# Gate-up bias behind each down product, row-group scatter, and the last two down weights loaded last in pieces

## What was changed

- In the loop the bias product (`gate_up_bias`) moves from before the activation's transposes to behind the down product; the selecting column exists twice.
- Each expert's rows are scattered by themselves. `y2` is now 128 x 512: columns 0 to 511 of the 64 rows on partitions 0 to 63, columns 512 to 1023 on partitions 64 to 127. `st`, the transposed one-hot weights, holds its 64 rows on both halves of the partitions, so a column half's product uses 64 rows of the array, and the other half's the other 64. The transposes of `wp` and the copy to `st` are done for each expert.
- In the last pair both experts' gate-up weights are loaded first, then the two down weights in pieces (three and five); the last goes to slots 0 and 1. TensorE does both gate-up products, then the two down products by pieces, with the last activation's transposes and a scatter between the pieces.
- At the end two squares of 1024 columns replace four of 512; VectorE multiplies by the gain while the root is taken, then ScalarE scales the first 128 tokens and VectorE the others.

```diff
-LAST_PARTS = [(0, 0), (1, 0), (0, 1), (1, 1)]
+LAST_PIECES = [((0, 4), (4, 6), (6, 8)), ((0, 2), (2, 4), (4, 6), (6, 7), (7, 8))]
...
+            def last_down(p):
+
+                for n, (first, end) in enumerate(LAST_PIECES[p]):
+                    j = first // 4
+                    if p == 0:
+                        sp.wait_ge(down_used, 4 * ahead_of_final + 2 + j + 1)
+                    else:
+                        sp.wait_ge(up_used, 2 * UP_SLOTS * final + j + 1)
+                    cols = slice(D * (first - 4 * j), D * (end - 4 * j))
+                    rows_of = w_down[0, (2 * final + p) % E, 4 * P * j:4 * P * j + 4 * P, :]
+                    src = rows_of.rearrange("(p k) n -> p (k n)", k=4)[:, cols]
+                    dst = expert[UP_SLOTS + j if p == 0 else j]
+                    sp.dma_start(dst[:, cols], src).then_inc(piece_landed[p][n], 16)
+
+            rest_of_next(2 * ahead_of_final, 0)
             for p in range(2):
-                rest_of_next(2 * ahead_of_final + p, p)
                 first_of_second(2 * ahead_of_final + p, p, True)
-            rest_of_next(2 * final, 0)
+            for p in range(2):
+                last_down(p)
...
+            def scatter(weights, end):
+
                 for t in range(T):
                     for half in range(2):
-                        pe.matmul(ps[:, 4 + 2 * t + half, :], st[:, t * P:t * P + P],
-                                  y2[:, 512 * half:512 * half + 512], start=False, stop=False,
-                                  skip_group_check=True)
+                        rows_of = slice(CAP * half, CAP * half + CAP)
+                        mm = pe.matmul(ps[:, 4 + 2 * t + half, :], weights[rows_of, t * P:t * P + P], y2[rows_of, :],
+                                       start=False, stop=end, skip_group_check=True)
...
+            def pair(m):
                 for p in range(2):
                     i = 2 * m + p
+                    up_product(i, p, m, False)
+                    pe.wait_ge(st_ready, i + 1)
                     pe.wait_ge(y_ready, i + 1)
+                    scatter(st[1 - p], False)
+                    next_tokens(i + 1)
+                    turn_act(i, 3)
+                    turn_gathered(i + 1)
 
                     pe.wait_ge(aT_ready, i + 1)
                     for q in range(F // P):
...
+                        down_rows(aT, 3, q, expert[UP_SLOTS + q // 4])
+                    gate_up_bias(i + 1, 1 - p)
...
+            up_product(2 * final, 0, final, True)
+            pe.wait_ge(st_ready, 2 * final + 1)
+            pe.wait_ge(y_ready, 2 * final + 1)
+            scatter(st[1], False)
+            next_tokens(2 * final + 1)
+            turn_act(2 * final, 3)
+            turn_gathered(2 * final + 1)
+            gate_up_bias(2 * final + 1, 1)
+            up_product(2 * final + 1, 1, final, True)
+            pe.wait_ge(aT_ready, 2 * final + 1)
+            last_down_pieces(0, 0, 1)
+            pe.wait_ge(st_ready, 2 * final + 3)
+            turn_act(2 * final + 1, 2)
+            last_down_pieces(0, 1, len(LAST_PIECES[0]))
+            pe.wait_ge(aT_ready, 2 * final + 2)
+            last_down_pieces(1, 0, 1)
+            pe.wait_ge(y_ready, 2 * final + 2)
+            scatter(st[0], False)
+            last_down_pieces(1, 1, len(LAST_PIECES[1]))
+            pe.wait_ge(last_rows, 1)
+            scatter(st[1], True)
...
+            for t in range(T):
+                act.wait_ge(last_scatter, 2 * t + 2)
...
+                act.activation(r_cu[:, 0:D], ps[:, 4 + 2 * t:6 + 2 * t, :].rearrange("p b n -> p (b n)"), ACT.Square,
+                               accum_out=stat[:, 4 + t:5 + t]).then_inc(fin_sumsq, 1)
...
+            v.wait_ge(zeroed, 2)
+            v.tensor_copy(wp.rearrange("p t (h n) -> p t h n", h=2)[:, :, :, 0:E],
+                          comb.unsqueeze(2).broadcast_to([P, T, 2, E])).then_inc(wp_ready, 1)
...
+                        v.wait_ge(down_used, 2 * i + 2)
+                        v.tensor_tensor(y2, ps[:, 3, :], g2h, ALU.mult).then_inc(y_ready, 1)
...
+            def final_gain(t):
+
+                v.wait_ge(fin_sumsq, t + 1)
+                v.tensor_tensor(x_sb[:, t, :], ps[:, 4 + 2 * t:6 + 2 * t, :].rearrange("p b n -> p (b n)"), nfb,
+                                ALU.mult).then_inc(fin_gain, 1)
```

More of the change, by code:

```diff
@@ L332, in block_kernel @@
         last_landed = [sem(f"last{n}_landed") for n in range(2 * TWICE)]
+        piece_landed = [[sem(f"last_down{p}_piece{n}_landed") for n in range(len(LAST_PIECES[p]))] for p in range(2)]
         ada_added = sem("ada_added")
@@ L619, in _ @@
                     blocks_of_second(2 * m + p, p)
+            def last_down(p):
[11 more added lines that the diff above has]
+            rest_of_next(2 * ahead_of_final, 0)
             for p in range(2):
-                rest_of_next(2 * ahead_of_final + p, p)
                 first_of_second(2 * ahead_of_final + p, p, True)
-            rest_of_next(2 * final, 0)
[L624 to L627, removed]
+            for p in range(2):
+                last_down(p)
+            for half in range(2):
+                cols = slice(512 * half, 512 * half + 512)
+                sp.wait_ge(y0_out, half + 1)
+                sp.dma_start(out_dram[0, :, cols], x_sb[:, 0, cols]).then_inc(stored, 16)
+            for half in range(2):
+                cols = slice(512 * half, 512 * half + 512)
+                sp.wait_ge(y1_out, half + 1)
+                sp.dma_start(out_dram[1, :, cols], x_sb[:, 1, cols]).then_inc(stored, 16)
             sp.wait_ge(stored, 16 * 2 * T)
@@ L1047, in _ @@
             turn_gathered(0)
-            pe.wait_ge(comb_ready, 2)
+            pe.wait_ge(wp_ready, 1)
             pe.wait_ge(routed, 1)
             for t in range(T):
[L1052 to L1058, removed]
+                mm = pe.transpose(ps[:, 3, S + t * P:S + t * P + P], wp[:, t, :], ident)
@@ L1067, in pair @@
-            def pair(m, last):
+                        rows_of = slice(CAP * half, CAP * half + CAP)
+                        mm = pe.matmul(ps[:, 4 + 2 * t + half, :], weights[rows_of, t * P:t * P + P], y2[rows_of, :],
+                                       start=False, stop=end, skip_group_check=True)
+                        if end:
+                            mm.then_inc(last_scatter, 1)
+            final = pe.value_load(last_pair[0:1, 0:1], min_val=E // 2 - 1, max_val=ROUNDS * E // 2 - 1)
@@ new lines, in up_product @@
+            def up_product(i, p, m, last):
+                pe.wait_ge(xg_ready, 2 * i + 1)
+                for k in range(KD):
+                    if k == 2:
+                        pe.wait_ge(xg_ready, 2 * i + 2)
+                        pe.wait_ge(wp_ready, i + 2)
+                        for t in range(T):
+                            mm = pe.transpose(ps[:, 2, t * P:t * P + P], wp[:, t, :], ident)
+                        mm.then_inc(wp_turned, 1)
+                    if k % 2 == 0:
+                        wait_up(pe, k // 2, m, p, last)
+                    buf = expert[slot(k // 2, p)]
+                    for j in range(2):
+                        for g in range(2):
+                            col = 2048 * (k % 2) + 1024 * g + 512 * j
+                            mm = pe.matmul(ps[CAP * g:CAP * g + CAP, j, :], xg[:, 2 * (k % 4) + k // 4, :],
+                                           buf[:, col:col + 512], start=False, stop=(k == KD - 1))
+                    if k % 2 == 1:
+                        mm.then_inc(up_used, 1)
@@ new lines, in down_rows, with turn_act @@
+            def down_rows(turned, bank, q, buf):
+                g, ch = q // 4, q % 4
+                for half in range(2):
+                    col = 1024 * ch + 512 * half
+                    mm = pe.matmul(ps[CAP * half:CAP * half + CAP, bank, :], turned[:, ch, CAP * g:CAP * g + CAP],
+                                   buf[:, col:col + 512], start=(q == 0), stop=(q == F // P - 1))
+                if ch == 3:
+                    mm.then_inc(down_used, 1)
+            def turn_act(i, bank):
+                pe.wait_ge(act_ready, i + 1)
+                for q in range(4):
+                    mm = pe.transpose(ps[:, bank, q * P:q * P + P], act_sb[:, q * P:q * P + P], ident)
+                mm.then_inc(act_turned, 1)
@@ L1069, in pair, with next_tokens @@
+            def next_tokens(i):
+                pe.wait_ge(hot_ready, i + 1)
+                pe.wait_ge(st_ready, i + 1)
+                gather()
+            def pair(m):
                 for p in range(2):
                     i = 2 * m + p
[L1071 to L1107, removed]
@@ L1109, in pair @@
-                    pe.wait_ge(act_ready, i + 1)
-                    pe.wait_ge(y_ready, i + 1)
[L1111 to L1115, removed]
+                    up_product(i, p, m, False)
+                    pe.wait_ge(st_ready, i + 1)
+                    pe.wait_ge(y_ready, i + 1)
@@ L1127, in pair @@
-                        if ch == 3:
```

(79 more changed lines are left out.)

79 lines of the change are left out of this document (35 added, 44 removed).

## What the kernel has to compute

```python
def expert_block(args):
    tok, wts, e = args
    xb = hf[tok]
    gu = jnp.dot(xb, w_gate_up[e]) + b_gate_up[e]
    glu = jnp.minimum(gu[:, ::2], SWIGLU_LIMIT)
    lin = jnp.clip(gu[:, 1::2], -SWIGLU_LIMIT, SWIGLU_LIMIT)
    act = glu * jax.nn.sigmoid(SWIGLU_ALPHA * glu) * (lin + 1.0)
    y = jnp.dot(act, w_down[e]) + b_down[e]
    return y.astype(jnp.float32) * wts[:, None]
...
x = x + g2 * moe(h, w_router, b_router, w_gate_up, b_gate_up, w_down, b_down)
return rmsnorm(x, normf_g)
```

## The kernel as it stood

| | |
|---|---|
| time, median of 3 runs | 1202.04 us (1201.13 to 1202.29) |
| the profiled execution's own time | 1202.73 us |
| its span | 1200.9 us |
| PE busy | 1148.3 us (96%) |
| PEld busy | 534.5 us (45%) |
| DVE busy | 427.1 us (36%) |
| ACT busy | 208.7 us (17%) |
| moved by DMA | 470.55 MB, mean 392 GB/s |

### Its profile

How to read it: one execution, slowest core, us unless ns; L and a number is a source line. 1 busy time by engine, 2 the same in 40 slices (tenths; PEclk the granted TensorE clock), 3 DMA queues, 4 the chain that set the end, 5 groups by cost and what they waited for, 6 DMA issues and landing times.

```text
span 1200.9 us, 14877 instructions
## 1 busy us (share of the span) xinstructions
PE 1148.3 (96%) x5981; PEld 534.5 (45%) x5981; DVE 427.1 (36%) x806; ACT 208.7 (17%) x333; POOL 21.0 (2%) x40
## 2 busy tenths in 40 slices
PE   7999999999999999999999999999999999999997
PEld 4787899984333333333333333323333333333332
DVE  4667776663233222222222222222322223222222
ACT  4346644341011010101010101010110101010001
POOL 1000010000000000000000000000000000000000
PEclk9999999999999999999999999989999999999999
DMA  9999456699999999999999999999999999999994
GB/s 337 394 359 338 167 194 240 254 387 382 393 436 427 430 434 427 431 433 427 432 433 427 432 433 427 426 429 430 428 414 434 428 430 434 428 430 433 423 428 204
DMA packets 52547, 470.55 MB, mean 392 GB/s; under 512 B 4399, under 2 KB 9980, under 8 KB 31526
## 3 DMA queue, kind: packets, MB, share of 16 engines
q1 hardware_dynamic: 50308, 467.99, 93.7%
q10 hardware_dynamic: 2210, 2.16, 0.6%
HBM read 469.08 MB, written 1.06 MB: 392 GB/s over the span
## 4 chain that ended last, share of the span: by engine, by line
PE 71%; DMA 22%; DVE 3%; ACT 2%; issue 1%; SPq 0%; ACTq 0%; DVEq 0%; POOLq 0%; POOL 0%
PE ps L1087 24%; PE ps L1125 16%; PE ps L855 14%; DMA expert<-in_w_gate_up 12%; DMA expert<-in_w_down 10%; PE ps L1061 5%; PE ps L1032 2%; PE ps L799 2%; PE ps L1013 1%; PE ps L1112 1%; ACT r_work L1329 1%; PE ps L712 1%; DVE r_v L1785 1%; PE ps L763 0%; DVE r_v L1782 0%
## 5 line engine op out<-in xcount | busy, mean ns | idle before, releaser
L1087 PE MATMUL ps<-expert,r_work 128*64 128x512 f32 x2048 | 449.8, 593 | 8.6 <-DMA expert<-in_w_gate_up 7.8
L1087 PEld LDWEIGHTS ps<-expert,r_work 128*64 128x64 f32 x2048 | 146.3, 137 | 295.2 <-issue 278.9
L1125 PE MATMUL ps<-expert,r_work 128*64 128x512 f32 x1024 | 237.4, 616 | 19.2 <-DMA expert<-in_w_down 10.8
L1776 DVE TENSOR_SCALAR r_v<-ps 128x512 f32<-128x512 f32 x32 | 22.1, 692 | 366.5 <-PE ps L1087 366.5
L1125 PEld LDWEIGHTS ps<-expert,r_work 128*64 128x64 f32 x1024 | 74.2, 141 | 160.4 <-issue 141.4
L1325 ACT ACTIVATE r_v<-r_v 128x512 f32<-128x512 f32 x32 | 20.2, 630 | 707.8 <-DVE r_v L1776 707.8
L1796 DVE TENSOR_TENSOR r_work<-ps,r_gb 64x512 f32<-64x512 f32 x64 | 44.0, 688 | 168.5 <-PE ps L1125 168.0
L1450 DVE TENSOR_TENSOR w_lo<-stage,w_hi 128x2048 fp32r<-128x2048 f32 x36 | 82.3, 2290 | 40.0 <-ACT w_hi L1183 40.0
L855 PE MATMUL ps<-x_hi,w_hi 128*128 128x256 f32 x304 | 87.3, 287 | 1.1 <-issue 1.0
L855 PE MATMUL ps<-x_lo,w_hi 128*128 128x256 f32 x304 | 86.0, 283 | 0.0
L855 PE MATMUL ps<-x_hi,w_lo 128*128 128x256 f32 x304 | 86.0, 283 | 0.0
(11 more groups left out here) (228 smaller groups left out, 878.5 us busy)
## 6 DMA issues: line engine op xcount, KB each, us to landing
expert<-in_w_gate_up SPq DMA_DIRECT2D x44, 4096.0 KB
expert<-in_w_down SPq DMA_DIRECT2D x64, 2048.0 KB, 18.5
expert<-in_w_gate_up SPq DMA_DIRECT2D x40, 2048.0 KB, 29.5
stage<-in_w_in SPq DMA_DIRECT2D x24, 1024.0 KB, 7.2
stage<-in_w_ada SPq DMA_DIRECT2D x16, 1024.0 KB, 8.9
ada_first<-in_w_ada SPq DMA_DIRECT2D x16, 256.0 KB, 6.6
ada_first<-in_w_ada SPq DMA_DIRECT2D x8, 512.0 KB, 11.6
stage<-in_w_o_attn SPq DMA_DIRECT2D x4, 1024.0 KB, 8.1
```

The lines of the kernel that those rows point to most:

```text
L1087: mm = pe.matmul(ps[CAP * g:CAP * g + CAP, j, :], xg[:, 2 * (k % 4) + k // 4, :], buf[:, col:col + 512], start=False, stop=(k == KD - 1))
L1125: mm = pe.matmul(ps[CAP * half:CAP * half + CAP, 3, :], aT[:, ch, CAP * g:CAP * g + CAP], expert[n][:, col:col + 512], start=(q == 0), sto ...
```

## Expected

Over the last pair the weight stream was taken to set the pace first and TensorE afterwards, TensorE setting the end. Savings of 4.6 + 1.4 - 0.4 = 5.6 us gave 1196.4 us, range 1193.5 to 1200.5.

## On the chip

The kernel needs nearly the same time, 0.27% less.

The changed kernel takes 1198.31 us (median of 9 runs, 1197.53 to 1200.24) against 1201.78 us (9 runs, 1200.96 to 1202.29) for the kernel before: ratio 0.9973, 95% interval 0.9965 to 0.9981. It is faster by about 3.5 us by the medians. The forecast was 1196.4 us, range 1193.5 to 1200.5.

The account below looks back on a forecast made before the run.

Parts of the forecast that it names:

- The end of the last down product: Last pair: TensorE's work summed from 1148.4 us ends at 1186.0 instead of 1190.6, saving 4.6 us.
- its 0.5 us of waiting for tokens: Last pair, before the last gate-up product: TensorE waits about 0.5 us for tokens.
- the forecast's own pace: Last gate-up product: 64 records at the pace of 16 in 3.5 us, put at 13.7 us.
- The reason that it stressed: Last pair: gate-up weights land about 19.5 us before the stream's end, near 1163, so the last gate-up product needn't wait.
- The row groups overlap: Scatters: the two row groups should overlap, as the bias's four do, so each expert's scatter takes 1.85 us.
- The rival of the forecast: Scatters: no overlap, 3.7 us per expert, pair's slack and tail's gain gone, end near 1203; slower overall got 0.06.
- I count 1.4 saved: Behind the last product: scatter 1.9 instead of 3.7 us, partly given back by wide squares and gain multiplies; 1.4 us saved.
- the forecast's saving of 5.6 us: Whole kernel: 4.6 us in the last pair plus 1.4 behind it, minus 0.4 for the routing.
- the 0.4 us lost to the routing: Routing before the loop: it gets a copy, up to 0.4 us lost.
- it hides the work: Loop: each expert gets 0.4 us more transposes and loses a short wait; the stream-limited pair hides it.
- the stream's end at 1182.6: Weight stream: the bytes stay the same, so its end is kept at 1182.6 us.
- TensorE and not the last piece sets the end: Last pair: TensorE ends at 1186.0, later than the last piece at 1182.6 plus one us.

## Afterwards

### Why the prediction was right in direction and too large in size

**Main cause of the outcome.** The kernel became 3.5 us faster by the medians, 1201.78 to 1198.31 us, mainly because the last pair of experts was put in a new order of loads and products. With the loop's order put back there (and the last down weights in whole slots), the changed kernel took 1201.03 us, 2.7 us more. Five of those eleven runs had a lower mean granted clock (0.996); over the runs of both kernels at 0.997 or more the new order is worth 2.1 us, and in the two traces the last down product ends 2.2 us sooner by it. The new order fills TensorE's idle time in front of the last down product. In the loop's order it waited 1.33 us for VectorE's activation chain and 0.77 us for ScalarE's copy; in the new order the previous expert's down product runs there. Part of this idle time is made by the change itself: in the kernel before, a scatter of 3.63 us covered VectorE's chain, and the scatter of 1.92 us no longer does.

**What is left, 0.8 to 1.4 us, was not separated.** By its interval the changed kernel with the loop's order is not told from the kernel before (ratio 0.9993, 0.9984 to 1.0002). One rival stands untested: the kernel before had a lower mean granted clock in all 39 of its runs beside the experiments (0.988 to 0.995, the changed kernel 0.996 to 0.999), and a down product at the lower level took 10.05 us instead of 7.09. These stretches lie where the weight stream sets the pace, so how much of them reaches the end stays open.

**The end of the last down product: right, to 0.4 us.** The forecast summed TensorE's work from 1148.4 us on to 1186.0, later than the last weights; it was 1185.6, with no wait in between. Two small errors balanced: its 0.5 us of waiting for tokens did not occur, and the last gate-up product took 14.0 us instead of 13.7 (the forecast's own pace, 16 records in 3.5 us, makes 14.0 for 64). The reason that it stressed was off in weight: the earlier landing of the last gate-up weights removes a wait of only 0.62 us of the kernel before, and in the loop's order with the changed scatter nothing waited for them either. The early weights are needed so that the product can be moved; what is gained is the hidden activation chain.

**The row groups overlap: right.** The scatter of 64 rows took 1.92 us, from its start to that of the next product, against 3.63 us with all products on one group of 64 rows. The Trainium skill (TensorEngine Tiling (Array Packing), Key Properties) says that different tiles of the array can load weights and multiply in parallel; the trace agrees. The rival of the forecast, no overlap and a time near 1203 us, is out. What the overlap is worth in time was not measured: issuing two products of one group and then two of the other left it in place (1.92 us), and the kernel took 1198.01 us.

**The step that failed: "I count 1.4 saved" behind the last product.** That part lost 0.6 us instead, from 10.3 to 10.9 us, so the term was too favourable by 2.0 us. By the two traces the forecast's saving of 5.6 us becomes 4.4: 2.0 us less here, 0.4 more up to the last down product (5.0 saved instead of 4.6), and none of the 0.4 us lost to the routing. The measured 3.5 is lower again because the traced execution of the kernel before was 0.95 us above its median.

The shorter last scatter did save 1.7 us, and it was spent in two places. The first is in front of the first store, which is issued 5.6 us behind the last down product against 5.5 before. The squares of 512 columns used to run beside the scatter; one square now takes 1024 columns, needs both column halves and starts no sooner (2.0 us behind the down product against 1.9). The root of the first 128 tokens then ends at 4.0 us against 4.7, but the gain multiply (1.17 us) started behind the square and ends only at 4.8, and a second pass applies the root. The second place is behind the first store, 5.3 us against 4.8, and for that the forecast had no term, as its count ended with the scaling. The last store is issued 0.7 us sooner than before (7.1 us behind the down product against 7.8), but it took 3.4 us to land and not 2.1. With the scaling put back into one VectorE instruction for each 512 columns the kernel took 1197.18 us, 1.1 us less than as changed: 0.3 us at the first store and, since stores issued over 2.0 us landed in 2.1, 0.8 us behind it.

The kernel makes the gain multiply wait for the square of the same tokens; both read the same two PSUM banks on all 128 partitions. From the start of the square to that of the multiply it is 1.6 us (1187.59 to 1189.19), so the multiply was not hidden under the square. The Trainium skill (PSUM — Partial Sum Buffer, PSUM bank collisions raise a hardware error) says that ScalarE and VectorE must not access the same bank and quadrant of the partitions at once, reads against reads included; no run here shows what would happen without the wait.

**The loop: right that it hides the work, with one shift that was missed.** A pair of experts free of weight waits took 54.6 us of TensorE before (340.9 to 395.6) and 55.3 after (twice 27.67); the stream's 58.5 us hid it (an estimate: 24 MB of weights, 25.2 million bytes, at 430 GB/s). The first down product now ended 2.4 us earlier, and a hole of the weight stream between 310 and 314 us closed: 316 GB/s against 423 over 10 us. The forecast kept the stream's end at 1182.6; it was about 1181.5. When the hole was closed in the kernel before, by moving its scatter behind the first down product, the time was 1201.51 us, no measurable gain. The hole was also not all that held the traced stream of the kernel before back: from 870 to 890 us it moved about 400 GB/s, the changed kernel's 433 to 441.

**The pieces: worth having.** The forecast said that TensorE and not the last piece sets the end; that holds with pieces. With the last two down weights loaded in whole slots TensorE waited 1.33 and 0.27 us for weights, and the kernel took 1199.06 us, 0.75 us more by the median, which alone isn't clear of the noise.

**The place of the bias product: not settled.** With it put back in front of the activation's transposes the kernel took 1199.15 us, 0.8 us more than as changed, with overlapping intervals. In the traces the last down product ended 0.7 us later, mostly because the last gate-up product waited 0.98 us for its tokens.

**The term for the routing, 0.4 us lost: not seen.** The first gate-up product began at 285.8 us after and at 286.1 before.

### What to carry to other kernels

When the stream of weights and TensorE need nearly the same time, a gain on one side shows only until the other takes over; look at what TensorE does behind the last wait for weights, and fill its idle gaps there with a product that is ready. For the last instance of a loop body it can pay to break the loop's order: load what feeds the long chain first, keep the simple product for the gap, and cut its weights into pieces. Before a step is shortened, look at what it covers: 1.33 us of the shorter scatter's 1.7 would have turned into idle time without the new order. Judge a shorter step near the end by when the first store is issued and when the last one lands: a wide square, a gain multiply that waits for it and a second pass left the first store where it was, and stores issued closer together landed later. Together they gave back more than the scatter's saving.

### What the runs showed of the hardware that was not expected

- Scatter products with 64 rows on the two row groups overlapped in the same way when issued as two of one group and then two of the other, as when alternating: 1.99 us for eight records in both. The Trainium skill (TensorE: Matmul & The Clock Gate, The mechanism) has products start and end strictly in the order of issue; by that rule the order in pairs should take about 2.7 us (an estimate: only the second and third of the four products can overlap, which leaves three quarters of the 3.63 us of one group), and the measured rows don't show it. Whether the products of a group were reordered on their way to the array, the records can't tell.
- A hole in the weight stream did not measurably pass on to the end. With it closed in the kernel before, the traced stream was done at about 1181.5 us instead of 1183, but the median moved by 0.28 us, with an interval that includes zero.
- Four 256 KB stores issued within 1.5 us landed in at most 3.3 or 3.4 us in each of five traces, and in at most 2.1 to 2.3 us in the three traces where they were issued over 2.0 to 2.3 us. In the changed kernel the stores moved at 369 to 381 GB/s until 1194.5 and then at 246, 29 and 4 GB/s in stretches of 0.5 us. Why the tail was so thin stays open.
- TensorE's granted clock was 0.50 for 20 us of the kernel before and, up to the last product, never so in the changed kernel, though both kept TensorE busy for 96% of the span or more. In the changed kernel with the loop's order put back, runs with a mean granted clock of 0.996 took 1201.74 to 1202.40 us and those with 0.998 or 0.999 at most 1201.03. Why the clock fell stays open.
